# A block of pooling and gated linear attention on eight cores: the last far products, the first own tiles and the final block in a new order

**Profiler page.** How to read it: one execution, slowest core, us unless ns; L and a number is a source line. 1 busy time by engine, 2 the same in 40 slices (tenths; PEclk the granted TensorE clock), 3 DMA queues, 4 the chain that set the end, 5 groups by cost and what they waited for, 6 DMA issues and landing times.

```text
span 608.2 us, 10398 instructions; the slowest of 8 cores (603.6 to 608.2 us)
## 1 busy us (share of the span) xinstructions
PE 539.1 (89%) x3364; PEld 476.5 (78%) x3364; DVE 423.7 (70%) x581; ACT 320.5 (53%) x485; POOL 224.0 (37%) x159
## 2 busy tenths in 40 slices
PE   2689879999999999787878989998999997999993
PEld 0346667878887787666778989998999997999993
DVE  0556667988888888668897784665555688757753
ACT  1325655767767775634674462345666553434331
POOL 1006011636464645544830560593000436715000
PEclk9787898999999999987987989999999998999997
DMA  7995132425262533411345212544333674796401
GB/s 224 331 353 184 70 138 105 138 106 157 88 216 71 197 95 120 151 61 26 131 140 173 71 64 86 198 141 138 130 102 117 217 269 139 259 315 224 173 1 69
DMA packets 19684, 91.02 MB, mean 150 GB/s; under 512 B 3232, under 2 KB 3232, under 8 KB 12848
## 3 DMA queue, kind: packets, MB, share of 16 engines
q1 hardware_dynamic: 18768, 85.12, 40.8%
q0 software_dynamic: 576, 4.19, 2.1%
q10 hardware_dynamic: 288, 1.05, 0.8%
HBM read 89.30 MB, written 1.05 MB: 149 GB/s over the span
## 4 chain that ended last, share of the span: by engine, by line
PE 63%; DVE 12%; issue 8%; DMA 8%; ACT 6%; SPq 1%; DVEq 1%; ACTq 0%; POOL 0%; POOLq 0%
PE ps L735 12%; PE ps L737 12%; PE ps L736 12%; DMA ada_w<-ada 4%; PE ps L663 3%; PE ps L664 3%; PE ps L665 3%; DMA gk_bias<-gkb 2%; PE ps L614 2%; PE ps L615 2%; PE ps L616 2%; DVE w_lo L1402 2%; PE ps L583 1%; PE ps L604 1%; ACT w_hi L1009 1%
## 5 line engine op out<-in xcount | busy, mean ns | idle before, releaser
L1402 DVE TENSOR_TENSOR w_lo<-stage,w_hi 128x1024 fp32r<-128x1024 f32 x82 | 127.1, 1576 | 55.4 <-ACT w_hi L1009 55.1
L1009 ACT ACTIVATE w_hi<-stage 128x1024 fp32r<-128x1024 f32 x82 | 85.2, 1056 | 101.0 <-PE ps L737 93.7
L735 PE MATMUL ps<-h_own_hi,w_hi 128*128 128x256 f32 (+1 forms) x384 | 112.0, 292 | 11.2 <-DVE w_lo L1402 10.7
L1813 POOL TENSOR_TENSOR m_sum<-m_sum,m_part 128x512 f32<-128x512 f32 x56 | 74.3, 1341 | 98.2 <-ACT m_part L1017 98.2
L736 PE MATMUL ps<-h_own_lo,w_hi 128*128 128x256 f32 (+1 forms) x384 | 110.4, 287 | 0.0
L737 PE MATMUL ps<-h_own_hi,w_lo 128*128 128x256 f32 (+1 forms) x384 | 110.3, 287 | 0.0
L735 PEld LDWEIGHTS ps<-h_own_hi,w_hi 128*128 128x128 f32 x384 | 74.7, 195 | 12.3 <-issue 12.2
L737 PEld LDWEIGHTS ps<-h_own_hi,w_lo 128*128 128x128 f32 x384 | 74.6, 194 | 0.0
L736 PEld LDWEIGHTS ps<-h_own_lo,w_hi 128*128 128x128 f32 x384 | 74.5, 194 | 0.1
L663 PE MATMUL ps<-kw_hi,xn_hi 128*128 128x512 f32 x112 | 47.7, 426 | 9.7 <-DVE kw_lo L1327 4.1
L1017 ACT ACTIVATE m_part<-ps,scale_bwd 128x512 f32<-128x512 f32 x56 | 38.0, 682 | 33.1 <-DVE m_sum L1413 28.5
(11 more groups left out here) (259 smaller groups left out, 1400.1 us busy)
## 6 DMA issues: line engine op xcount, KB each, us to landing
stage<-chunks SPq DMA_DIRECT2D x41, 1024.0 KB, 5.0
xs<-xr SPq DMA_DIRECT2D x17, 512.0 KB, 5.7
ada_w<-ada SPq DMA_DIRECT2D x8, 1024.0 KB, 13.9
xt<-xt SPq DMA_DIRECT2D x16, 512.0 KB, 6.7
xr_s<-xr SPq DMA_DIRECT2D x13, 512.0 KB, 4.8
gate_w<-ada POOLq DMA_DIRECT2D x4, 1024.0 KB, 7.9
gk_in<-gk SPq DMA_DIRECT2D x9, 256.0 KB, 6.8
wk_in<-wk SPq DMA_DIRECT2D x4, 512.0 KB, 21.3
```

Source lines behind the costliest of these rows:

```text
L735: pe.matmul(bank, lhs[0], rhs[0], start=first, stop=False)
L1009: act.activation(w_hi[n % 2][:, :, cols], stage[n % STAGES][:, :, cols], ACT.Copy).then_inc(chunk_hi, 1)
L1402: dve.tensor_tensor(w_lo[n % 2][:, :, cols], stage[n % STAGES][:, :, cols], w_hi[n % 2][:, :, cols].bitcast(F32), ALU.subtract).then_inc(c ...
L1813: pool.tensor_tensor(m_sum[1][:, c, :], m_sum[1][:, c, :], m_part[n % 2][:, :], ALU.add).then_inc(m_bwd_added, 1)
```

**Timings so far.**

| what | value |
|---|---|
| median of three runs | 611.29 us |
| the profiled execution | 609.79 us |
| its slowest core, span | 608.2 us |
| cores | 603.6 to 608.2 us |
| TensorE busy | 539.1 us (89%) |
| VectorE busy | 423.7 us (70%) |
| ScalarE busy | 320.5 us (53%) |
| mean granted clock of the slowest core | 0.946 |
| chain that ended last | PE 63%, DVE 12%, issue 8%, DMA 8%, ACT 6% |

**Computes.**

```python
ada = silu(c) @ w_ada + b_ada
shift, scale, gate = split(ada, 3)
h = rms_norm(x, g_pre) * (1.0 + scale) + shift          # x: 2048 x 1024
p_in, p_gate, q, k, v, gla_gate, lr_f, lr_b, bg_pool, bg_gla = split(h @ w_in)
a = (multiscale_pool(p_in) @ pool_w) * pool_scale        # windows 2, 4, 8, 16
y_pool = (a * silu(p_gate)) @ w_proj_pool
la_f = log_sigmoid(lr_f @ gk_up_fwd + gk_bias_fwd) / 16  # la_b likewise
o = gla(q, k, v, la_f, diag) + flip(gla(flip(q, k, v, la_b)))   # 4 heads, 128 keys, 256 values
y_gla = (rms_norm(o, gla_norm_g) * silu(gla_gate)) @ w_proj_gla
merged = sigmoid(bg_pool) * y_pool + sigmoid(bg_gla) * y_gla
x = x + gate * rms_norm(merged @ w_out, g_post)
```

**Modification.** The last far products and the start of the own part are written out in one order for each engine: the low rank product of the own tiles and the first block of key columns run between far products 47 and 48, the own gate logits of the first direction among the last eight. The sync of all engines behind the far part goes; single semaphores take its place. ScalarE instead of VectorE scales and shifts the two own tiles. A third pair of buffers for a split chunk lies where the decayed keys were, for the third chunk alone. The far products keep three banks to the end. The last output block is worked tile by tile, each with a bank of its own: squares, norm, and storing (the second tile in two halves); a logarithm on ScalarE is placed after the second output block.

```diff
+    w_hi.append(nc.alloc_sbuf_tensor_at("w_hi2", [P, KT, CHUNK], F32R, offset=kw_place[0][1]).ap())
+    w_lo.append(nc.alloc_sbuf_tensor_at("w_lo2", [P, KT, CHUNK], F32R, offset=kw_place[0][1] + part).ap())
...
-    KD_BANK = M_BANK[1:]
+    FIN_BANK = 4
+
+    KD_BANK = (M_BANK[2], R_BANK)
     LAST = KT * (SLOTS - 1)
-    LAST_BANKS = M_BANK + K_BANK + M_BANK
+    PRODUCTS = KT * SLOTS
 
     def m_bank(n):
-        return M_BANK[n % 3] if n < LAST else LAST_BANKS[n - LAST]
+        return M_BANK[n % 3]
+
+    def w_slot(n):
+
+        return n if n < 3 else (n + 1) % 2
...
@@ block.tensor
+            suffix(FAR - 1)
+            for n in range(LAST - 2, LAST):
+                far_product(n)
             own_low_rank()
+            pe.wait_ge(kd_ready, FAR - 1)
+            channel_product("k", 0, own)
             spread_rstd(HALO_TILE)
+            for n in range(LAST, LAST + 3):
+                far_product(n)
+            pe.wait_ge(kd_ready, FAR)
+            pe.wait_ge(xt_normed, TILES)
+            pe.wait_ge(lr_own_ready, 1)
+            own_logits(0)
+            for n in range(LAST + 3, LAST + 5):
+                far_product(n)
+            pe.wait_ge(kd_bwd_step, 2 * SLOTS)
+            pe.matmul(ps[:, KD_BANK[1]], ones[:, :], m_sum[1][:, 0, :], start=True, stop=True).then_inc(kd_summed, 1)
+            for n in range(LAST + 5, PRODUCTS):
+                far_product(n)
             end_stage(pe, TAIL)
...
-            pe.wait_ge(kd_ready, FAR)
+            pe.wait_ge(kd_fwd_added, SLOTS)
+            pe.wait_ge(m_part_ready, PRODUCTS - 2)
+            pe.matmul(ps[:, KD_BANK[0]], ones[:, :], m_sum[0][:, 0, :], start=True, stop=True).then_inc(kd_summed, 1)
             pe.wait_ge(dec_ready, FAR)
-            pe.wait_ge(m_part_ready, LAST + 4)
-            for d in range(2):
-                channel_product("k", d, own)
-                if d == 0:
-                    pe.wait_ge(m_part_ready, KT * SLOTS)
-                    pe.wait_ge(kd_fwd_added, SLOTS)
-                    pe.matmul(ps[:, KD_BANK[0]], ones[:, :], m_sum[0][:, 0, :], start=True, stop=True).then_inc(kd_summed, 1)
-                    pe.wait_ge(kd_bwd_step, 2 * SLOTS)
-                    pe.matmul(ps[:, KD_BANK[1]], ones[:, :], m_sum[1][:, 0, :], start=True, stop=True).then_inc(kd_summed, 1)
-                    pe.wait_ge(lr_own_ready, 1)
-                    pe.wait_ge(xt_normed, TILES)
-                own_logits(d)
+            channel_product("k", 1, own)
+            own_logits(1)
             end_stage(pe, KEYS)
             for j in range(2):
                 channel_product("q", j, own)
...
+                    if j == 3 and tl == 1:
+                        bank = ps[:, FIN_BANK]
...
@@ block.scalar
+            def modulate(t):
+
+                act.wait_ge(xt_normed, t + 1)
+                for k in range(KT):
+                    a = xt[t % 2][:, k, :]
+                    act.activation(a, a, ACT.Identity, scale=h_scale[:, k:k + 1], bias=h_shift[:, k:k + 1]).then_inc(h_full, 1)
...
+                last = n - 2 if n >= 5 else n - 3
+                if n == 2:
+                    act.wait_ge(m_done, PRODUCTS)
...
+            t = FAR - 1
+            decay(t - 1)
+            log_abs(t)
+            log_exp(t)
+            split_kw(t - 1)
+            log_ln(t)
+            log_hi(t)
+            bwd_share(LAST - 6)
+            split_gk(SLOTS)
+            modulate(FAR)
+            split_h(FAR)
+            bwd_share(LAST - 5)
+            modulate(FAR + 1)
+            bwd_share(LAST - 4)
+            split_h(FAR + 1)
+            decay(t)
+            split_xn(t - 1)
+            split_half(0, 0)
+            bwd_share(LAST - 3)
+            split_half(0, 1)
+            split_kw(t)
+            bwd_share(LAST - 2)
+            split_xn(t)
+            bwd_share(LAST - 1)
+            act.wait_ge(lr_own_done, 1)
+            act.activation(lr_own[:, :], ps[:, R_BANK, 256:512], ACT.Copy).then_inc(lr_own_hi, 1)
+            split_h(HALO_TILE)
             take("k", 0, k_own[:, 0:2, :], ACT.Copy)
+            bwd_share(LAST)
+            split_half(1, 0)
+            bwd_share(LAST + 1)
+            split_half(1, 1)
+            for n in range(LAST + 2, LAST + 6):
+                bwd_share(n)
+            spread_shift(1)
+            bwd_share(LAST + 6)
+            spread_shift(2)
+            bwd_share(LAST + 7)
             split_gk(SLOTS + 1)
-            spread_shift(1)
-            spread_shift(2)
+            end_stage(act, TAIL)
             split_chunk(2)
             spread_shift(3)
             spread_shift(4)
+            split_chunk(3)
+            spread_shift(5)
+            take("k", 1, k_own[:, 2:4, :], ACT.Copy)
+            spread_shift(6)
+            split_chunk(4)
+            spread_shift(7)
+            spread_shift(8)
             own_soft_plus(0)
-            spread_shift(5)
-            spread_shift(6)
-            take("k", 1, k_own[:, 2:4, :], ACT.Copy)
-            spread_shift(7)
-            split_chunk(3)
-            spread_shift(8)
             end_stage(act, KEYS)
             begin_stage(act, QUERIES)
-            for j in range(2):
-                split_chunk(j + 4)
-                take("q", j, q_own[:, 2 * j:2 * j + 2, :], ACT.Copy, float(P) ** -0.5)
-                split_m(0, j)
+            split_m(0, 0)
+            split_m(0, 1)
+            take("q", 0, q_own[:, 0:2, :], ACT.Copy, float(P) ** -0.5)
+            take("q", 1, q_own[:, 2:4, :], ACT.Copy, float(P) ** -0.5)
+            split_chunk(5)
             end_stage(act, QUERIES)
...
+                        act.activation(rs, fin_ss[:, tl, 3:4], ACT.Ln, scale=1.0 / D, bias=fin_part[:, tl:tl + 1]).then_inc(fin_logged, 1)
+                        act.wait_ge(fin_logged, tl + 2)
+                        act.activation(rs, rs, ACT.Exp, scale=-0.5).then_inc(fin_rough, 1)
+                if j == 1:
+                    act.activation(fin_rs[:, :], fin_ss[:, :, 0], ACT.Ln, bias=one_col[:, :]).then_inc(fin_logged, 1)
+                    act.wait_ge(fin_logged, 1)
...
@@ block.vector
+            t = FAR - 1
+            fwd_share(LAST - 6)
+            add_bias(t)
+            fwd_share(LAST - 5)
+            decay_keys(t - 1)
+            diagonal(t + 2)
+            add_kd_fwd(SLOTS - 2)
+            log_decay(t)
+            split_kw(t - 1)
+            log_lo(t)
+            norm_xt(FAR + 1)
+            split_gk(SLOTS)
+            fwd_share(LAST - 4)
+            split_h(FAR)
+            fwd_share(LAST - 3)
+            split_h(FAR + 1)
+            decay_keys(t)
+            fwd_share(LAST - 2)
+            split_half(0, 0)
+            inverse_rms(HALO_TILE // 2)
+            diagonal(HALO_TILE)
+            split_kw(t)
+            split_half(0, 1)
+            fwd_share(LAST - 1)
+            split_rows(t - 1)
+            split_rows(t)
+            norm_xt(HALO_TILE)
+            dve.wait_ge(lr_own_hi, 1)
+            dve.tensor_tensor(lr_own[low, :], ps[low, R_BANK, 256:512], lr_own[low, :].bitcast(F32), ALU.subtract).then_inc(lr_own_ready, 1)
+            modulate_halo()
+            split_h(HALO_TILE)
+            add_kd_fwd(SLOTS - 1)
+            fwd_share(LAST)
+            fwd_share(LAST + 1)
+            split_half(1, 0)
+            fwd_share(LAST + 2)
             own_logits(0)
+            fwd_share(LAST + 3)
+            split_half(1, 1)
+            for n in range(LAST + 4, PRODUCTS):
+                fwd_share(n)
             split_gk(SLOTS + 1)
+            end_stage(dve, TAIL)
+            for c in range(1, 3):
+                add_shift(c)
             split_chunk(2)
-            for c in range(1, 5):
+            for c in range(3, 5):
                 add_shift(c)
             own_logits(1)
             split_chunk(3)
-            for c in range(5, CS):
+            add_shift(5)
+            split_chunk(4)
+            for c in range(6, CS):
                 add_shift(c)
-            own_sums(0)
             end_stage(dve, KEYS)
             begin_stage(dve, QUERIES)
-            split_chunk(4)
             split_m(0, 0)
+            split_m(0, 1)
             split_chunk(5)
-            split_m(0, 1)
+            own_sums(0)
             end_stage(dve, QUERIES)
             begin_stage(dve, STATES)
+            dve.wait_ge(item_done, ITEM_AT["q", 0] + 1)
             own_differences(0)
             for h in range(HEADS):
                 if h + 1 < HEADS:
@@ -1620,11 +1665,13 @@
                     split_m(h + 1, 1)
                 if h == 1:
                     own_sums(1)
+                    split_chunk(h + 6)
                     own_differences(1)
                 n = ITEM_AT["S", h]
                 dve.wait_ge(item_done, n + 1)
                 dve.tensor_copy(flat(state[:, h, :, :]), ps[:, n % RING]).then_inc(dve_took, 1)
-                split_chunk(h + 6)
+                if h != 1:
+                    split_chunk(h + 6)
             end_stage(dve, STATES)
...
```

(160 more changed lines are left out.)

121 lines of the change are left out of this document (34 added, 87 removed).

**Effect.** New time over old: 0.9669, so faster.

The kernel after takes 590.87 us (median of four runs, 588.9 to 592.0), against 610.8 us for the kernel before on the same chip: a ratio of 0.9669, 95% interval 0.964 to 0.9698. The forecast was 599.0 us and a range of 594 to 605; the gain is 20 us where 12 were forecast. Some executions of the experiments had a group of cores at a lower clock for long stretches, so the experiments are read by stretches of one traced execution, as means over the cores without that (eight where no number is said).

The account below looks back on a forecast made before the run. It took TensorE's idle time around the join of the far and own parts, and the chain behind its last matmul, as what the change could take: 611.3 - 6 - 3 - 3.3 = 599.0 us, between 594 and 605.

Parts of the forecast that it names:

- granted clock of 0.83 and 0.85: TensorE's granted clock before the change: 0.83 from 270 to 290 us, 0.85 from 300 to 335 us; given no saving.
- 6 us on weight chunks: Between 250 and 335 us, 6 of TensorE's 10.7 us of waits for low halves of weight chunks would go.
- 3 us on other waits: Between 250 and 335 us, 3 of 8.4 us waiting for last log decay, inputs' low part and a bank would go.
- 3.3 us at the end: Behind the last matmul: table load 1.28 us, one finishing pass 1.2, squares, sum and copy about 0.8 would leave the path.
- The term for waits: TensorE's waits between 250 and 335 us: 6 us fewer on weight chunks and 3 us fewer on three other waits.
- at VectorE's pace: From 300 to 335 us the own part starts at VectorE's pace: VectorE busy 29.93 of 35 us, TensorE 26.61.
- the third buffer: At the weight chunks: the third no longer waits for the first to be used up; no size of its own.
- the scaling leaves VectorE: Scaling of the own tiles leaves VectorE, whose backlog TensorE meets later; no size of its own.
- The feared stall: TensorE held by ScalarE about 1 us at each of 14 last products: 14 us, some 613 us total; slower given 0.05.

**Why the prediction was right in its direction and wrong in its size.**

**The main cause.** The change gains 20 us, and 14.7 of them because TensorE loses less time between its last product of far keys and the first matmul of the scores (here called the join): 151.3 us before, 136.6 after, as means of the eight cores. 8.7 us of that are gaps that close (23.9 us to 15.2). 6.0 us are the same matmuls taking less time outside the gaps (127.4 us to 121.4), while the time in which TensorE's granted clock is 1.2 instead of 2.4 GHz falls from 24.8 to 4.7 us. Another 4.0 us come from the end, where 10.55 us behind the start of the last matmul become 6.53, and 1.0 us from the stages between.

**The step that failed: the clock had no term.** The prediction named the granted clock of 0.83 and 0.85 around the join, and then summed only waits: 6 us on weight chunks, 3 us on other waits and 3.3 us at the end. What was missing is the lower clock that comes with a wait. On the slowest core of before, seven gaps of 1.94 to 3.64 us each have a stretch of 3.4 or 6.8 us at half the clock that begins between 0.8 us before and 1.5 us after the gap's end. It is no rule of one gap, one stretch: an eighth gap of 2.18 us on that core has none of its own, nor have the gaps of 2.8 us ahead of the second query block on five of the other cores, and one core of the kernel after has waits of 2.02, 2.12 and 2.08 us in the join with the clock at 1.00 throughout. With filler matmuls put into three gaps of the kernel before (ahead of the two query blocks and the first value block), the stretches there vanished on all eight cores, and the clock from 300 to 330 us rose from 0.83 to 1.00. The Trainium skill, page "TensorE: Matmul & The Clock Gate", section "Part 1: The HAM clock gate", says that the slow level is the default and that activity of the array lifts it; the filled gaps agree, 0.83 without the filler and 1.00 with it.

**The term for waits was near only as a sum.** 9 us were forecast and 8.7 measured, but the parts differ. By the mean of the cores, the waits for low halves of chunks fell by 10.2 us over the join (14.65 to 4.43), where 6 were forecast of the 10.7 that lie before 335 us. The other three waits (last log decay, low part of the inputs, banks) fell by 2.4 us (8.3 to 5.9), where 3 were forecast. And waits of 3.8 us came that the sum did not have: 1.9 us for the low part of the far sums, 0.8 for the low half of the own tiles, and 1.1 more in which the profile shows nothing that was waited for. That the sum came out is luck.

**But a faster clock is not by itself a gain.** With those gaps filled the kernel before took 0.995 of its time (0.9885 to 1.0015), and the join 151.2 us. TensorE came sooner to a later value chunk, but its low half from VectorE was ready only 1.4 us sooner; TensorE waited 3.5 us there instead of 2.5, and was longer at the lower clock again. In the kernel after, the chunks' low halves are also waited for less (4.4 us over the join instead of 14.7), so the faster matmuls find their next operand sooner; this link is argued and not tested by itself. That the own part (the core's own two tiles of positions) goes at VectorE's pace, as the prediction said from 29.93 busy of 35 us, is in line with this run.

**Which part of the change gave it.** Not one. Put back one at a time into the kernel after, the order of splits, shifts and scans on ScalarE and VectorE costs the join 3.4 us, the scaling of the own tiles on VectorE 3.4, the first own key block behind the far products 2.8, the barrier 2.1. Three of them together (all but the scaling) cost 5.9 us, less than their sum of 8.3, so they share waits.

**A wrong reason: the third buffer.** The prediction counted on the third chunk no longer waiting for the first to be used up. With two pairs of buffers and all else as after, the join takes 136.5 us against 136.6. The waits for chunks fell with the order of the work: with the old order of splits, shifts and scans they are 7.7 us again instead of 4.4.

**Right: the scaling leaves VectorE.** With it back on VectorE the low rank product of the own tiles waits 5.7 us for them instead of 1.1, and the join is 3.4 us longer.

**The end: right up to the last store.** 3.3 us were forecast, 4.0 measured by the two traces and 4.1 with the old end put back alone. From the start of the last matmul to the end of VectorE's last pass it is 7.38 us before and 4.09 after, the forecast 3.3: the table load of 1.28 us leaves the path, one pass over the last tile (1.41 us) replaces two (2.48 us), and squares, sum and copy are of one tile. The 0.7 us more lie behind that pass, where 3.17 us become 2.44; the last store there is half a tile instead of a whole one, which was not undone alone. The page "ScalarE: Activation LUTs" of the Trainium skill, section "Table sets: the hidden batching unit", has logarithm and exponential in one set, so that one load serves both; the trace agrees, with no load between them behind the last matmul.

**The feared stall.** The other side of the forecast was TensorE held up by ScalarE at each of the last products, 14 us. The mechanism is there but small: waits of far products for a bank, which ScalarE and VectorE empty, grew from 1.9 us in one wait to 5.3 us in five on the slowest cores. With the scaling back on VectorE they were 3.1 us. The last eight far products also have three banks after where they had five before; what that costs was not tested.

**What stays open.** Three parts back leave 8.8 us between 142.5 and 151.3. The scaling would take 3.4 of them if it adds, which was not tried. For the other 5.4 the traces show candidates that were not undone alone: TensorE's gap of 3.64 us ahead of the last suffix sum, for the low part of the last log decay, which is gone in the new order of the last far tile's work, and the wait of 2.5 us for a later value chunk, ahead of which VectorE did the scan and differences of the second direction before and does the split first after.

**What to carry to other kernels.**

Where the granted clock is under 1.00 beside gaps of the matmul engine, write two terms for each gap that closes: its length, and what the lower clock at it costs. Half of that stretch is an upper bound and no estimate: here 20.1 us fewer at the lower clock would be 10.0 us by it, and 6.0 came. Count the second only if the engine that fed the gap also gets earlier; otherwise the faster matmuls just wait at its next result, as the filled gaps did. Check a forecast wait by wait, since a sum can come out by luck. Take apart a rewrite by putting its parts back one at a time and two or three together: here four parts cost 2.1 to 3.4 us each when put back, of a gain of 14.7 in the join, and the part with the most visible purpose, a third buffer, nothing.

**What the hardware showed that was not expected.**

With gaps of up to 5.1 us, 23.9 us in all, an otherwise busy TensorE was at half clock for 24.8 us of the 151.3. 61 extra matmuls in its gaps cost no time: the kernel with them ran at 0.995 of before. They kept the clock at 1.00 from 300 to 330 us, with 27.76 us busy of 30 against 23.62.
